# Squares of seven more norm tiles added over channel blocks on VectorE, ahead of the statistics products

**Profile.** How to read it: one execution, slowest core, us unless ns; L and a number is a source line. 1 busy time by engine, 2 the same in 40 slices (tenths; PEclk the granted TensorE clock), 3 DMA queues, 4 the chain that set the end, 5 groups by cost and what they waited for, 6 DMA issues and landing times.

```text
span 1486.8 us, 23334 instructions; the slowest of 8 cores (1478.3 to 1486.8 us)
## 1 busy us (share of the span) xinstructions
PE 1420.9 (96%) x8436; PEld 717.4 (48%) x8564; DVE 729.8 (49%) x1159; ACT 452.0 (30%) x671; POOL 48.3 (3%) x100
## 2 busy tenths in 40 slices
PE   5899979999999999999999999999999999999995
PEld 2356565544444444445444444544444444445443
DVE  2654356764616464134377565443615313426366
ACT  4644354542010101100446346542010110010344
POOL 0110000000000000000000000000000000000000
PEclk9999978999999999999999999999999999999998
DMA  9685889221303020222027567840302022201023
GB/s 214 125 175 158 194 218 199 37 58 26 80 29 67 20 58 15 41 46 57 2 57 133 98 119 134 149 86 1 69 18 58 15 45 42 57 1 30 8 85 143
DMA packets 58845, 117.54 MB, mean 79 GB/s; under 512 B 4479, under 2 KB 42879, under 8 KB 51022
## 3 DMA queue, kind: packets, MB, share of 16 engines
q0 software_dynamic: 12672, 67.77, 25.8%
q1 hardware_dynamic: 46062, 48.27, 11.0%
HBM read 161.05 MB, written 24.44 MB: 125 GB/s over the span
## 4 chain that ended last, share of the span: by engine, by line
PE 85%; DVE 5%; issue 4%; ACT 3%; DMA 2%; DVEq 0%; SPq 0%; ACTq 0%
PE ps L428 67%; PE ps L505 6%; PE ps L715 4%; PE ps L537 2%; PE ps L596 1%; PE ps L456 1%; DVE CH L1256 1%; PE ps L476 1%; DVE YF L1624 1%; DVE HT L1163 1%; PE ps L440 1%; DVE XT L1294 1%; DMA XT<-xt 1%; DVE XT L1318 1%; PE ps L552 1%
## 5 line engine op out<-in xcount | busy, mean ns | idle before, releaser
L428 PE MATMUL ps<-HT,RB 128*128 128x512 bf16 (+1 forms) x3314 | 722.4, 375 | 5.1 <-DVE XT L1318 1.0
L428 PEld LDWEIGHTS ps<-HT,RB 128*128 128x128 bf16 x3392 | 329.4, 98 | 379.5 <-issue 2.4
L428 PE MATMUL ps<-HID,RB 128*128 128x512 bf16 (+1 forms) x1413 | 304.3, 374 | 4.1 <-DVE XT L1318 2.4
L1318 DVE TENSOR_TENSOR XT<-ps,XT 128x512 f32<-128x512 f32 (+1 forms) x328 | 217.5, 676 | 74.9 <-PE ps L428 74.5
L428 PEld LDWEIGHTS ps<-HID,RB 128*128 128x128 bf16 x1440 | 140.3, 98 | 164.3 <-issue 3.2
L1307 DVE TENSOR_TENSOR HID<-ps,SGB 128x512 bf16<-128x512 f32 (+2 forms) x114 | 64.7, 581 | 230.5 <-PE ps L428 206.7
L1307 DVE TENSOR_TENSOR HID<-ps,SG 128x512 bf16<-128x512 f32 (+1 forms) x110 | 64.0, 594 | 204.6 <-PE ps L428 178.3
L966 ACT ACTIVATE SGB<-ps 128x512 f32<-128x512 f32 (+2 forms) x114 | 57.4, 509 | 339.7 <-PE ps L428 338.4
L966 ACT ACTIVATE SG<-ps 128x512 f32<-128x512 f32 (+1 forms) x110 | 57.2, 522 | 336.3 <-PE ps L428 335.7
L886 ACT ACTIVATE HT<-XT 128x1024 bf16<-128x1024 f32 (+2 forms) x64 | 80.1, 1266 | 112.1 <-DVE XT L1318 49.1
L1163 DVE SCALAR_TENSOR_TENSOR HT<-XT,VEC,RSTD 128x512 bf16<-128x512 f32 x112 | 75.8, 745 | 45.2 <-ACT RSTD L898 45.2
(11 more groups left out here) (153 smaller groups left out, 938.2 us busy)
## 6 DMA issues: line engine op xcount, KB each, us to landing
RB<-w_in POOLq DMA_DIRECT2D x16, 1024.0 KB, 12.1
RB<-w_gate POOLq DMA_DIRECT2D x10, 1024.0 KB, 10.7
RB<-w_up POOLq DMA_DIRECT2D x10, 1024.0 KB, 11.5
RB<-w_down POOLq DMA_DIRECT2D x10, 1024.0 KB, 8.3
RB<-w_out POOLq DMA_DIRECT2D x8, 1024.0 KB, 14.0
csc<-STG SPq DMA_DIRECT2D x14, 544.0 KB, 8.0
y_p<-YF SPq DMA_DIRECT2D x6, 1024.0 KB, 3.9
CH<-csc SPq DMA_DIRECT2D x8, 576.0 KB, 8.8
```

Source lines behind the costliest of these rows:

```text
L428: ins = pe.matmul(PS[b][:, :cols], w, x, start=(i == 0), stop=(i == len(pairs) - 1))
L1318: dve.tensor_tensor(out=xtile(t, m), in0=PS[banks.of[("dm", l, s, t, m)]][:, :w], in1=xtile(t, m), op=ALU.add).then_inc(*n.tick("xd", l, s ...
```

**Starting point.**

| | before |
|---|---|
| time, median of 3 runs | 1489.1 us (lowest 1485.97) |
| profiled execution: time / span of its slowest core | 1487.86 / 1486.8 us |
| TensorE matmul busy | 1420.9 us (96%) |
| VectorE busy | 729.8 us (49%) |
| ScalarE busy | 452.0 us (30%) |
| granted TensorE clock, mean of the slowest core | 0.987 |
| chain that ended last | TensorE 85%, VectorE 5%, issue 4%, ScalarE 3% |
| TensorE waiting at the statistics line (L456) for squares / for pair sums | 15.0 us, 8 times / 6.5 us, 2 times |

**Task.**

```python
def _rmsnorm(x, g):
    xf = x.astype(jnp.float32)
    y = xf * lax.rsqrt(jnp.mean(xf * xf, axis=-1, keepdims=True) + RMS_EPS)
    return (y * g.astype(jnp.float32)).astype(x.dtype)
...
        xp = xp + op                       # op: mixer of _rmsnorm(xp): conv (layer 0), gMLP (layer 1)
        xp = xp + _swiglu(_rmsnorm(xp, ffn_norm_g[i]), ffn_w_gate[i], ffn_w_up[i], ffn_w_down[i])
...
    y_prompt = _rmsnorm(xp, final_norm_g)
```

**Patch.** Seven tiles join `SUMMED`: `sg` 3, `f0` 0 to 3, `f1` 2 and 3. For each, one `pair_sum` (two VectorE instructions behind a wait for the squares) is put into VectorE's program, and `norm_stat` on TensorE then waits for the pair sum and issues 2 matmuls in place of 8.

```diff
-SUMMED = [("sg", 0), ("sg", 1), ("sg", 2), ("f1", 0), ("f1", 1), ("fi", 0), ("fi", 1), ("fi", 2)]
+SUMMED = [("sg", 0), ("sg", 1), ("sg", 2), ("sg", 3), ("f0", 0), ("f0", 1), ("f0", 2), ("f0", 3),
+          ("f1", 0), ("f1", 1), ("f1", 2), ("f1", 3), ("fi", 0), ("fi", 1), ("fi", 2)]
...
         for m in range(4):
             add_pw2(1, m)
+        pair_sum("f0", 0)
         for i in range(4):
             ln_both(2, i, i + 1)
             add_pw2(1, 4 + i)
         add_sample(("p2", 4, 7), ("x1", 4, 7))
         norm("f0", 0)
+        pair_sum("f0", 1)
         for m in range(4):
             add_pw2(2, m)
         ln_sub(3)
...
         ln_mul(3)
         hidden(0, 0, 2, 0)
         hidden(0, 0, 3, 0)
+        pair_sum("f0", 2)
         norm("f0", 1)
         for m in range(8):
             add_pw2(3, m)
...
             hidden(0, 0, j, 1)
             if j == 1:
                 norm("f0", 2)
+            if j == 2:
+                pair_sum("f0", 3)
...
         last_slice(0, "sg", norm)
 
+        pair_sum("sg", 3)
         bias_sample("xb2", V_BOUT)
...
         for m in range(4, 8):
             add_out(2, m)
+        pair_sum("f1", 2)
         for m in range(4):
             add_out(3, m)
...
         add_sample(("om", 4, 7), ("xo", 4, 7), 4)
+        pair_sum("f1", 3)
         dve.wait_ge(*n.at("nvo"))
```

**After the run.** The kernel needs nearly the same time, 0.47% more.

| | before | after |
|---|---|---|
| time, median | 1488.51 us (14 runs) | 1493.42 us (14 runs) |
| ratio to before, 95% interval | | 1.0047 [1.0027, 1.0066] |
| profiled span of the slowest core | 1486.8 us | 1494.1 us |
| VectorE busy | 729.8 us | 742.4 us |
| granted TensorE clock, mean of the slowest core | 0.987 | 0.980 |

The kernel became slower by 0.47%: 1488.5 x 0.0047 = 7.0 us, from 4.0 to 9.8 by the interval. In some executions, whatever the kernel, the cores of a die show a lower granted clock and run longer (one of the kernel after took 1723.9 us), so the ratios leave such executions out, and the mean core spans further down leave such a die out. In both traces the slowest core is core 6, and what follows is core 6 unless another is named.

What follows compares the result with a forecast made beforehand. The prediction took TensorE to bound the kernel nearly everywhere, just behind VectorE before FFN 0. About 5 us lost at f0 against 3.9 us saved elsewhere made about 1 us slower: 1490 us, range 1484 to 1495 us.

Steps and rivals of the forecast that it cites:

- What is saved and what is added: Each of seven tiles: six matmuls off TensorE save 1.30 us; the pair sum adds 1.23 + 0.69 = 1.92 us to VectorE.
- f0 0, 1, 2 delay what TensorE waits for by 3 x 1.92 = 5.8 us: Before FFN 0, three sums stand in VectorE's chain ahead of TensorE's waits at 269 and 313 us: 5.8 us of delay.
- What TensorE saves there only makes it wait longer: Before FFN 0, TensorE's savings before 313 us only lengthen its wait; f0 2, behind it, gives back 1.3 us: 4.5 us lost.
- f0 as a whole loses 5 us: Stage before FFN 0, all four tiles: 4.5 us lost at f0 0 to 2, 0.6 us at f0 3, about 5 us slower.
- f0 3 waits 1.9 us and saves 1.3: Last f0 tile: the sum starts at 333.65 us, when TensorE now starts those statistics; 0.6 us lost.
- At sg 3 VectorE has room and 1.3 us is saved: Last tile before the gMLP: VectorE has room, the sum is ready before TensorE asks, and 1.30 us is saved.
- f1 2 and f1 3 save 2.6 us: At f1 2 and f1 3 VectorE has room and sums are ready before TensorE asks: 1.30 us saved per tile.
- The sum, 1 us slower and so no difference: Whole kernel: f0 about 5 us slower against 3.9 us saved at sg 3, f1 2, f1 3; 98% within 2%.

**Why the prediction was right or wrong.**

The main cause of the 7.0 us is three pair sums on VectorE, those of tiles 0, 1 and 2 of f0, the norm before FFN 0. They stand in the chain of VectorE work that TensorE awaits there. With these three alone taken out of the changed kernel, TensorE's time between the statistics of f0 0 and f0 3 fell from 77.1 to 71.0 us (68.9 before the change), and the mean span of a core was 0.5 us above that of the kernel before (give or take 0.8) in place of 5.6. Of these 6.1 us in the stage, 4.6 are VectorE's delay of TensorE, net of the matmuls saved, and 1.5, up to 2.8 on the slowest core, are the half clock that followed the second wait. The second cause is the pair sum of sg 3, the last tile before the gMLP, with 2.3 us.

- What is saved and what is added. Six matmuls less were to be 1.30 us each and a pair sum 1.92 us. Right: f1 2 to f1 3 is shorter by 1.29 us on every core, and the new sums take 1.22 + 0.69 us. The Trainium skill (VectorE: DVE Perf Modes, "The perf-mode tier table (the rule you actually need)") lists a bf16 `tensor_tensor` in SBUF at 1224 ns; the trace agrees, with 1.22 us for 2048 elements.
- f0 0, 1, 2 delay what TensorE waits for by 3 x 1.92 = 5.8 us. Right in size, and in full: VectorE's residual sum for the last tile moved by 5.1 us while the stage began 0.67 us earlier. The step misread what TensorE waits for at 313 us. It is not the residual sum but a PSUM bank that ScalarE frees behind VectorE's norm of f0 1: on six of eight cores of the kernel before TensorE waits 1.31 us for it, and the 1.52 us of core 6 is the same wait with one matmul record missing. Both stand behind the same VectorE work and moved by 5.1 us, so the sum did not suffer.
- What TensorE saves there only makes it wait longer. Right: with these twelve matmuls given back to TensorE the stage took 76.2 us by cores' mean, not more than the 77.1 us with them gone.
- f0 as a whole loses 5 us. Too small: 5.5 to 8.1 us on single cores. The step priced a longer wait at its length and the matmuls behind it at the speed that they had before. On core 6 the second wait became 3.24 us, the granted clock fell from 1.00 to 0.50 (1.2 GHz), and the 24 matmuls behind it took 8.0 us in place of 5.2; five more cores had 0.50 there for some time. With that wait filled by 14 matmuls that nobody reads, the clock stayed at 1.00, every core had 75.5 to 75.9 us in the stage in place of 75.7 to 78.3 in the changed kernel, and the kernel was 2.7 us slower than before in place of 7.0 (by the mean span of a core, 3.6 in place of 5.6). Without the half clock f0 costs 5.3 us, which is the predicted 5. On this the Trainium skill (TensorE: Matmul & The Clock Gate, "What's actually happening") says: "the default state is throttled, and activity releases the throttle"; the trace agrees, with 0.50 behind a TensorE idle of 3.24 us on core 6.
- f0 3 waits 1.9 us and saves 1.3. Right: the wait is 1.93 us, and with f0 0, 1 and 2 left out the stage has 71.0 us, 2.1 more than before, and 1.3 less right behind it.
- At sg 3 VectorE has room and 1.3 us is saved. Wrong, and this is the step with the wrong sign. The sum was ready before TensorE asked for it, at 803.9 us, as the step had it. But the step looked only at who waits for the sum, not at what stands behind it in VectorE's order: the V statistics, for which ScalarE had already been idle 3.33 us, and whose scale ScalarE computes before it gets to U, the gMLP's other branch, whose PSUM banks TensorE needs back for the spatial products. U came 1.95 us later, TensorE 1.28 us earlier, and it waited 2.75 us where it had waited for nothing. In the kernel with this sum alone that wait is there too, and the stretch around it is 65.6 us against 63.4. In place of -1.3 us stands +2.3 us: 1.9 us, the pair sum in full, on the three cores of that kernel whose clock stayed at 1.00, and more on the five that had 0.50 behind the wait. There was no room here: in the kernel before, TensorE already waited (0.26 us on six of eight cores) some 20 us into this stretch for a product of VectorE that itself starts when U is done.
- f1 2 and f1 3 save 2.6 us. Right: twice 1.29 us, and the kernel with these two alone took 0.9991 of the time before [0.9980, 1.0002], its mean core span being 2.4 us shorter.
- The sum, 1 us slower and so no difference. Wrong: 0.47% slower [0.27, 0.66]. The two mis-sized terms are sg 3, by 3.6 us (2.3 against -1.3), and f0, by 1.8 us on the mean core (6.9 against 5.1) and 3.0 us on core 6, nearly all of it the half clock. With them the sum is 6.6 us by cores' mean, where the mean core span grew by 5.6 us (give or take 0.7). The time, 1493.42 us, lies in the range of 1484 to 1495 us.

What stays open: between the statistics of f1 1 and f1 2 TensorE sometimes has a gap of 0.6 to 1.6 us that no engine explains, and the stretch is then up to 3.6 us longer than the 68.1 us of the changed kernel, which has no such gap; it appears in the kernel before and in those with a part of the change. Nor do the runs show why the clock fell behind the second wait on some cores and not on others.

**What to carry to other kernels.**

Work taken off the busiest engine is worth only what is left after the order of the engine that takes it over: ask what stands behind the new instructions in that engine's program and who is already waiting for it, not only whether the new result is there in time. Where the receiving engine leads, even for a stage of 70 us in a kernel whose TensorE is 96% busy, leave the work on TensorE; move it only where the row behind it waits for TensorE, as at f1 2 and f1 3. And where a TensorE wait grows, as here from 1.3 to 3.2 us, price the matmuls behind it at half speed too: six of eight cores had that for some time.

**What the runs showed of the hardware.**

- Whether the clock falls behind a wait of one length differs from core to core. With the four f0 sums alone, seven cores waited 3.24 us at the second place; three of them kept 1.00 behind it, and four had 0.50 for a while. Shorter waits can be enough: in the changed kernel TensorE waited 2.74 to 2.76 us for U at the start of the gMLP, and all eight cores had 0.50 there for some time; in the kernel with the pair sum of sg 3 alone five of eight did. In the kernel before, the waits of 0.98 and 1.31 us in the stage before FFN 0 were followed by 1.00 on every core. The time of that stage therefore falls into groups, near 75.5, 77.2 and 78.3 us, and the time, that of the slowest of eight cores, takes the worst of them.
- Half clock cost time only where TensorE led afterwards. Behind the first wait, of 4.2 us, it was there on all eight cores of the changed kernel (0.57 from 268 to 276 us on core 6), and with the second wait filled, where all eight cores had it too, the stage could still be 75.47 us, as VectorE set the end of the next wait.
